# Two LayerNorm-1 steps, not one, behind each pair of output products

## The diff under test

In the 20 steps, `drain(n)` puts the next n entries of `todo` into the list. Before, a step took two entries if the next was an `hT`, else one; now it takes two each time. The entries and their order stay as they were. Before, the eight VectorE entries stand behind steps 1, 2, 3, 4 and 9, 10, 11, 12, and the `hT` in pairs behind 5 to 8 and 13 to 16. Now VectorE's stand in pairs behind steps 1, 2 and 7, 8, and the `hT` in pairs behind 3 to 6 and 9 to 12. LayerNorm 1 of tiles 1 and 2 is drained from other places, which the diff does not touch.

```diff
@@ -215,7 +215,7 @@
             steps.append(("stat", 1))
             todo += norm_order(1)
         else:
-            drain(2 if todo and todo[0][0] == "hT" else 1)
+            drain(2)
     steps.append(("hsave", 0))
     for t in range(2):
         for i in range(8):
```

## What the kernel has to compute

```python
z = einsum('nte,ed->ntd', mixed, w_out)            # output products
h = layer_norm(DN_ALPHA * x + z, ln1_g, ln1_b)     # LayerNorm 1
f = einsum('ntf,fd->ntd', square(relu(einsum('ntd,df->ntf', h, w_up))), w_down)
y = layer_norm(DN_ALPHA * h + f, ln2_g, ln2_b)
```

## Baseline

| | us |
|---|---|
| median of 3 runs | 1590.39 |
| lowest and highest | 1588.73, 1591.02 |
| the profiled execution's own time | 1587.09 |
| its span, slowest core (core 7) | 1586.0 |
| spans of the eight cores | 1574.5 to 1586.0 |
| PE (TensorE) busy | 1510.7 (95%) |
| DVE (VectorE) busy | 942.9 (59%) |
| ACT (ScalarE) busy | 521.8 (33%) |
| POOL (GpSimd) busy | 337.6 (21%) |

### Profiler output for the unedited kernel

The page is one execution under the profiler, slowest core; times in us unless marked ns, Lnnn a source line. Parts: engine busy times, 40 slices in busy tenths (PEclk is TensorE's granted clock), DMA queues, the critical chain, the costliest instruction groups (busy, mean ns, idle before and its releaser), DMA issues.

```text
span 1586.0 us, 32441 instructions; the slowest of 8 cores (1574.5 to 1586.0 us)
## 1 busy us (share of the span) xinstructions
PE 1510.7 (95%) x12280; PEld 1138.3 (72%) x12280; DVE 942.9 (59%) x1336; ACT 521.8 (33%) x1066; POOL 337.6 (21%) x310
## 2 busy tenths in 40 slices
PE   4999999999989899889999999999999999999986
PEld 3766557887657687678678687786786877765775
DVE  0599999999556436663545454454454444442774
ACT  0001222433867512383024042050240420402566
POOL 3000000000021134312042051240420512301342
PEclk9999999999989999999999999999999999999998
DMA  9995984566499761625444744646447444592122
GB/s 138 141 165 95 160 143 98 120 108 123 62 157 174 146 139 47 136 61 123 91 74 88 132 81 71 141 83 123 91 81 133 81 80 81 110 182 57 54 83 81
DMA packets 85623, 171.75 MB, mean 108 GB/s; under 512 B 25520, under 2 KB 66384, under 8 KB 76256
## 3 DMA queue, kind: packets, MB, share of 16 engines
q0 software_dynamic: 43152, 114.53, 45.3%
q1 hardware_dynamic: 42320, 55.15, 13.6%
HBM read 260.80 MB, written 40.19 MB: 190 GB/s over the span
## 4 chain that ended last, share of the span: by engine, by line
PE 82%; DMA 7%; DVE 4%; issue 3%; ACT 2%; POOL 1%; DVEq 0%; ACTq 0%; POOLq 0%; SPq 0%
PE psum L1437 25%; PE psum L705 24%; PE psum L1357 13%; PE psum L1356 12%; PE psum L1364 5%; DMA slots<-winP 3%; DMA vc<-cvP 3%; DVE acc L1650 2%; DMA xr<-xTP 1%; DMA v<-vscr 1%; DVE acc L1623 1%; ACT acc L1594 1%; PE psum L804 1%; DVE acc L1743 1%; PE psum L1480 1%
## 5 line engine op out<-in xcount | busy, mean ns | idle before, releaser
L1437 PE MATMUL psum<-hid,raw 128*128 128x344 bf16 x2688 | 393.3, 309 | 1.6 <-ACT hid L1565 1.6
L1437 PEld LDWEIGHTS psum<-hid,raw 128*128 128x128 bf16 x2688 | 262.9, 98 | 130.3 <-issue 1.9
L1047 DVE SCALAR_TENSOR_TENSOR cacc<-u_ext,pch_s,cacc 128x1062 f32<-128x1062 bf16 x210 | 264.5, 1318 | 1.1
L1736 DVE TENSOR_TENSOR acc<-psum,acc 128x344 f32<-128x344 f32 x240 | 124.0, 517 | 152.7 <-PE psum L1437 152.7
L705 PE MATMUL psum<-xo_s,slots 128*128 128x344 bf16 (+2 forms) x1344 | 200.2, 311 | 1.3 <-DMA slots<-winP 1.3
L705 PEld LDWEIGHTS psum<-xo_s,slots 128*128 128x128 bf16 x1344 | 131.4, 98 | 69.9 <-issue 2.0
L1554 ACT COPY tmp<-psum 128x516 f32<-128x516 f32 x72 | 42.1, 585 | 369.8 <-PE psum L1357 369.8
L1266 POOL TENSOR_TENSOR ln_Q<-ln_Q,tmp 128x172 f32<-128x172 f32 (+5 forms) x105 | 97.5, 932 | 173.5 <-ACT tmp L1588 89.5
L1304 POOL TENSOR_TENSOR raw<-raw 128x2048 bf16<-128x2048 bf16 x24 | 97.7, 4070 | 134.6 <-DVE X L1680 134.6
L551 POOL DMA_DIRECT2D slots<-winP x36 | 19.2, 541 | 370.0 <-PE psum L705 331.6
L1560 ACT ACTIVATE tmp<-tmp 128x516 f32<-128x516 f32 x96 | 60.6, 631 | 93.5 <-DVE tmp L1706 60.5
(11 more groups left out here) (202 smaller groups left out, 2734.3 us busy)
## 6 DMA issues: line engine op xcount, KB each, us to landing
raw<-wupP POOLq DMA_DIRECT2D x32, 1024.0 KB, 8.8
raw<-wdnP POOLq DMA_DIRECT2D x28, 1024.0 KB, 7.9
slots<-winP POOLq DMA_DIRECT2D x36, 512.0 KB, 10.9
wo<-woutP POOLq DMA_DIRECT2D x16, 512.0 KB, 19.9
ks<-ck SPq DMA_DIRECT2D x8, 1020.0 KB, 10.9
vs<-cv SPq DMA_DIRECT2D x8, 1020.0 KB, 14.8
koutT<-kst SPq DMA_DIRECT2D x24, 172.0 KB, 5.3
xr<-xTP SPq DMA_DIRECT2D x16, 258.0 KB, 7.7
```

The source lines that it names most:

```text
L1047: dve.h.scalar_tensor_tensor(out=o, in0=i_, scalar=pch[:, ch, j:j + 1], in1=o, op0=ALU.mult, op1=ALU.add).then_inc(*M.up("tap", ch, j))
L1437: mm = pe.h.matmul(ps(b, n), w[:, (1, 0, 3, 2)[2 * h2 + f2], j % 2, p, :], hid[(4 * blk + p) % 5][:, f2, t0:t0 + n], start=(k == 0), stop= ...
L1736: dve.h.tensor_tensor(out=a, in0=p, in1=a, op=ALU.add).then_inc(*M.up("acc", *step))
```

## Measured

New time over old: 0.9961, so close to no change.

| | before | after |
|---|---|---|
| median of the timed runs, us | 1591.01 | 1585.01 |
| after / before, 95% interval | | 0.9961 (0.9948 to 0.9975) |
| the profiled execution's own time, us | 1587.09 | 1585.38 |
| its span, slowest core, us | 1586.0 (core 7) | 1584.3 (core 6) |
| PE busy, us | 1510.7 | 1506.9 |

What follows compares the result with a forecast made beforehand. TensorE sets the time in most of the span, but between 640 and 680 us it waits for VectorE. Of 10.6 us idle an estimated 6.5 us is gained: 1590.4 - 6.5 = 1584 us, between 1579 and 1591.

Steps and rivals of the forecast that it cites:

- TensorE idles here for VectorE, 10.6 us: Between 640 and 680 us TensorE idles 10.6 us, waiting for VectorE to empty PSUM banks and for tile 1's sum.
- VectorE is late for two reasons, slow loads and then the operations: 640 to 680 us: VectorE waits 11.2 us for residual loads, then runs four operations, about 2.6 us each, before TensorE's products.
- The first half only changes places and the banks cover that: Steps 1 to 4: the first half's four operations only change places, which the PSUM banks should cover; no cost counted.
- Two operations in a row hold product 9 up by about 2 us: Tile 1's product 9: two successive normalising operations delay it about 2 us, so not all 10.6 us comes back.
- The copies on ScalarE leave the way of tile 1's squares: Behind the stall, ScalarE's copies no longer stand in the way of tile 1's squares; no size given.
- What follows is a chain through TensorE and moves up with it: Behind the stall, the rest is a chain through TensorE and should move up with the estimated 6.5 us gain.
- The way to a slower end, residual loads issued later into those of w_up: Paired operations free residual buffers later; loads meet w_up's, stalling VectorE another 5 us: 1595 us; chance of slower 0.08.

## Looking back

### Why the prediction was right

It forecast 1584 us (6.5 us less); the median came to 1585.0 us (6.0 us less). The main cause was named rightly: **the four normalising operations of tile 0's second half now run on VectorE while it would wait for the residual's loads, and no longer stand behind that wait, between VectorE and the PSUM banks that TensorE needs.** Moving them alone took the stretch from tile 0's to tile 1's statistics from 64.69 to 59.43 us (means of cores 0 to 3 in both), 5.3 us; with the loads of w_up taken out of that stage, so that VectorE never waited, the same move was worth 1.2 us. So 4.1 of the 5.3 us hang on the wait. Its steps, one by one:

- *TensorE idles here for VectorE, 10.6 us.* Right in kind. The figure is that of the slowest core; the mean of the eight was 8.6 us (5.3 between products, 3.3 before the statistics), 4.2 us after, of which 0.9 before the statistics.
- *VectorE is late for two reasons, slow loads and then the operations.* Shown: with the loads of w_up put later the wait for the residual was 0 on all eight cores and TensorE did not pause between products even in the old order. The six banks cover the operations alone, but not the wait and the operations behind it. The prediction had the two kinds of load share queues; in the trace the residual's stand in SyncE's queue and those of w_up in GpSimd's, and what is shown is that beside them a residual load of 86 or 172 KB took up to 15.8 us to land (core 0), and at most 3.4 us with w_up later.
- *The first half only changes places and the banks cover that.* Wrong by 1.4 us. Moving the second half alone gave 58.53 us, the whole change 59.91 (57.33 and 58.57 on two cores with like waits for loads). With the first half in pairs VectorE's own operations took about a microsecond longer in total, some of them beside GpSimd's. On the same two cores it came to product 8 of tile 1 30.14 us behind the statistics instead of 28.92, and TensorE's wait behind the two multiplications was 2.92 us instead of 1.71; on six of eight cores the clock fell after it.
- *Two operations in a row hold product 9 up by about 2 us.* TensorE's wait behind them was 2.9 us on all eight cores, and where the clock fell the product behind it took about 1.6 us more. With the second half moved alone the wait was 1.7 to 1.8 us.
- *The copies on ScalarE leave the way of tile 1's squares.* They did, but what they stood in front of was the mean: with VectorE's operations moved and the copies left late, the time from TensorE's sum to VectorE's use of the mean was 4.34 us, with the copies moved too 3.05, and the stretch, on two cores with like waits for loads, was 1.1 us shorter. The sum had no term of its own for it.
- *What follows is a chain through TensorE and moves up with it.* Right: from tile 2's statistics on, 15.15 us and then 870.0 us to the end before, 15.15 and 869.8 after.
- *The way to a slower end, residual loads issued later into those of w_up.* It did not come: VectorE's waits for the residual fell from 8.06 to 3.45 us.
- *What the prediction did not see at all:* the line also serves steps 18 and 19, where tile 1's LayerNorm begins. Two subtractions instead of one stand there in front of the last output product of tile 2, and the stretch from tile 1's to tile 2's statistics grew from 18.77 to 20.11 us on every core, 1.35 us given back. With those steps as before, and only the second half moved, it was 18.8 to 19.6 us.

The balance of the traces is -5.0 + 1.35 = -3.7 us as the mean of the cores, against 6.0 us by the runs (4.0 to 8.3), so the traces leave some of the time unaccounted for. Part of it is that the kernel's time is that of the slowest core: the slowest lay 6.0 us above the mean of the eight before (17 executions), 4.4 us after (five). That is another 1.6 us or so, which makes 5.3 us, within the interval. The first stretch differs by 4 to 5 us between the cores of one execution (62.3 to 67.1 us before, 58.4 to 62.5 after), with their waits for loads, and there is one profiled execution of each kernel; whether the rest is that scatter was not settled. That the price of 6.5 us came so near is in part luck: a first-half cost of 1.4 us and a tile-1 cost of 1.35 us were missing, a gain of about 1 us on ScalarE was not counted, and the idle time was read on the core that had most of it.

### What to carry to other kernels

Where an engine waits for loads and then has a block of its own work to do ahead of what others need, look for a way to move the block into the wait, and read both from that engine's timeline on several cores (here a wait of 8.1 us and a block of about 10 gave 5.3 us). A rule that spreads work over steps serves every user of the list: go through each step that it reaches before pricing it, since here the same edit was a gain in one place (6.4 us, with the copies), a small loss in a second (1.4 us) and another in a third (1.35 us). A test that takes the wait away in both orders tells a filled wait from a better order.

### What the runs showed of the hardware

TensorE's clock fell after a single wait of 2.9 us, and not on every core. Behind it, in the kernel after, the granted clock in the stretch from 640 to 660 us was 0.91 or 0.92 on six cores and 1.00 on two, with waits alike to 0.03 us. On core 0 it was, over the product behind the wait (stretch, us; then busy time and count of PE, PEld, DVE, ACT and POOL; granted clock, DMA share, GB/s):

```profile
648.40:652.40 4.00, 3.94 (x17) 2.21 (x18) 3.40 (x7) 3.27 (x7) 2.67 (x4) 0.59 0.54 110
```

that is, between its two levels of 1.2 and 2.4 GHz and near the lower. With only the second half moved, behind a wait of 1.71 us on core 0:

```profile
647.50:651.00 3.50, 3.42 (x31) 2.68 (x32) 2.87 (x7) 2.74 (x6) 2.15 (x4) 1.00 0.37 100
```

and 1.00 in the stretch from 640 to 660 us on all eight. Shorter waits did it too, on fewer cores: in the changed kernel with the first four loads of w_up put later, behind a wait of 2.18 or 2.19 us on every core, the clock over the 4 us behind it was 0.67 on core 2 and 1.00 on the other seven. And a longer one did not always: in the kernel before, behind the wait of 3.11 us in front of tile 1's statistics, it was 0.60 to 0.70 on seven cores and 1.00 on core 2. There the second stretch was 18.76 to 18.78 us on all eight, so that fall cost no time on the path.

VectorE's additions take longer beside GpSimd's. The same addition on 172 columns, core 0 of after:

```profile
632.46 0.34 DVE L1603 TENSOR_TENSOR ln_S<-ln_S,acc 128x172 f32<-128x172 f32 x1 [0.17 <-DVE acc L1623]
...
642.25 0.85 DVE L1603 TENSOR_TENSOR ln_S<-ln_S,acc 128x172 f32<-128x172 f32 x1 [0.17 <-DVE acc L1623]
```

The second meets this one on GpSimd:

```profile
642.00 1.51 POOL L1266 TENSOR_TENSOR ln_Q<-ln_Q,tmp 128x344 f32<-128x344 f32 x2 [5.15 <-ACT tmp L1518]
```

The Trainium skill, page "SBUF — State Buffer", section "SBUF: two separate sides", says that VectorE and GpSimd share a pair of ports as an exclusive lock, held for a whole instruction, also where VectorE reads two operands from SBUF against a GpSimd operation that reads SBUF. The trace agrees: 0.34 us alone, 0.85 us beside GpSimd. Over the eight cores of this kernel, between 600 and 690 us, the 38 additions on 172 columns with no GpSimd operation beside them took 0.34 us each, the 82 that overlapped one 0.34 to 1.07 us, 0.84 in the median.
